# Cross-attention scores of the decoding samples, cut into four parts among the convolution's channels of an eight-core hybrid decoder layer

## The diff under test

The scores of a sample are computed in four parts, one behind each of the first four channels of its three tiles: multiply of key half 0, reduce of half 0, multiply of half 1, reduce of half 1. Keys are loaded in two halves with a semaphore each; q has a second pair of buffers (`rtl`, `vnw`), and values have a semaphore for each half. ScalarE casts the value halves behind its second and fourth channel, and takes the exponential behind its fifth. TensorE multiplies by the values after the gate tile that follows stage 2, and VectorE scales the result behind the next channel. The amount of arithmetic is unchanged, and so are the bytes loaded.

```diff
-        Kc, Vc, Vcb, QB = XF, [fv(t) for t in (WA[0], WA[1], WB[0], WB[1])], hnT2, [fv(KtG), fv(VtG)]
+        Kc, Vc, Vcb, QB = XF, [fv(t) for t in (WA[0], WA[1], WB[0], WB[1])], hnT2, [[fv(KtG), fv(VtG)], [fv(rtl), fv(vnw)]]
...
         def io_cache(E, b):
 
-            if b:
-                E.wait_ge("s_red", (b - 1, 1))
-            E.e.dma_start(out=Kc[:, :].rearrange("m (t d) -> m t d", d=D), in_=cmk[b].rearrange("(t m) d -> m t d", m=128)).then_inc(*K.to("s_kc", b, 16))
             for n in range(2):
-                E.e.dma_start(out=QB[n], in_=qmid[b:b + 1, n * 512:(n + 1) * 512].partition_broadcast(128)).then_inc(*K.to("s_q", (b, n), 16))
+                if b >= 2:
+                    E.wait_ge("s_red", (b - 2, 1))
+                E.e.dma_start(out=QB[b % 2][n], in_=qmid[b:b + 1, n * 512:(n + 1) * 512].partition_broadcast(128)).then_inc(*K.to(f"s_q{b % 2}", (b, n), 16))
+            for mt in range(2):
+                if b:
+                    E.wait_ge("s_red", (b - 1, mt))
+                E.e.dma_start(out=Kc[:, mt * D:(mt + 1) * D], in_=cmk[b][mt * 128:(mt + 1) * 128, :]).then_inc(*K.to(f"s_kc{mt}", b, 16))
             if b:
                 E.wait_ge("s_vcb", (b - 1, 3))
             for n in range(4):
-                E.e.dma_start(out=Vc[n], in_=cmv[b][n // 2 * 128:(n // 2 + 1) * 128, n % 2 * 512:(n % 2 + 1) * 512]).then_inc(*K.to("s_vc", (b, n), 16))
+                E.e.dma_start(out=Vc[n], in_=cmv[b][n // 2 * 128:(n // 2 + 1) * 128, n % 2 * 512:(n % 2 + 1) * 512]).then_inc(*K.to(f"s_vc{n // 2}", (b, n), 16))
...
-        def act_sxattn(E, b):
-            E.wait_ge("s_vc", (b, 3))
+        def act_svalues(E, b, half):
+            E.wait_ge(f"s_vc{half}", (b, half * 2 + 1))
             if b:
                 E.wait_ge("s_ov", b - 1)
-            for n in range(4):
+            for n in (half * 2, half * 2 + 1):
                 E.e.activation(out=Vcb[:, n * 512:(n + 1) * 512], in_=Vc[n], func=AF.Copy).then_inc(*K.to("s_vcb", (b, n)))
+
+        def act_sexp(E, b):
             E.wait_ge("s_red", (b, 1)); E.wait_ge("s_vcb", (b, 3))
             E.e.activation(out=Pm[:, :], in_=SCs[:, :], func=AF.Exp, scale=XHD ** -0.5).then_inc(*K.to("s_pm", b))
 
-        def dve_sscore(E, b):
-            E.wait_ge("s_q", (b, 1)); E.wait_ge("s_kc", b)
+        def dve_sscore(E, b, part):
+            mt = part // 2
+            E.wait_ge(f"s_q{b % 2}", (b, 1)); E.wait_ge(f"s_kc{mt}", b)
             if b:
                 E.wait_ge("s_pm", b - 1)
-            for n in range(4):
-                k = Kc[:, n * 512:(n + 1) * 512]
-                E.e.tensor_tensor(out=k, in0=k, in1=QB[n % 2], op=ALU.mult).then_inc(*K.to("s_pr", (b, n)))
-            for mt in range(2):
-                E.wait_ge("s_pr", (b, mt * 2 + 1))
-                E.e.tensor_reduce(out=SCs[:, mt * 4: mt * 4 + 4], in_=Kc[:, mt * D:(mt + 1) * D].rearrange("p (h d) -> p h d", d=XHD), axis=AXX,
-                                  op=ALU.add).then_inc(*K.to("s_red", (b, mt)))
+            if part % 2 == 0:
+                for n in range(2):
+                    k = Kc[:, mt * D + n * 512: mt * D + (n + 1) * 512]
+                    E.e.tensor_tensor(out=k, in0=k, in1=QB[b % 2][n], op=ALU.mult).then_inc(*K.to("s_pr", (b, mt * 2 + n)))
+                return
+            E.wait_ge("s_pr", (b, mt * 2 + 1))
+            E.e.tensor_reduce(out=SCs[:, mt * 4: mt * 4 + 4], in_=Kc[:, mt * D:(mt + 1) * D].rearrange("p (h d) -> p h d", d=XHD), axis=AXX,
+                              op=ALU.add).then_inc(*K.to("s_red", (b, mt)))
...
@@ pe_proj
-                if kind == "qkv":
-                    b, stage = at_tile(blk, o)
-                    if stage == 2:
-                        pe_soutput(E, b)
+                if kind == "qkv" and at_tile(blk, o)[1] == 2:
+                    ready.append(at_tile(blk, o)[0])
+                if ready and kind != "qkv":
+                    pe_soutput(E, ready.pop())
...
@@ act_proj
                         act_conv(E, blk, ch)
+                        b, stage = at_tile(blk, o)
+                        if b is not None and stage * CPT + j in (1, 3):
+                            if b == SEQS[blk][0]:
+                                E.wait_ge("fin", (blk - 2, NT - 1))
+                            act_svalues(E, b, stage)
+                        if b is not None and stage * CPT + j == 4:
+                            act_sexp(E, b)
...
-                if kind == "qkv" and at_tile(blk, o)[1] == 1:
-                    if at_tile(blk, o)[0] == SEQS[blk][0]:
-                        E.wait_ge("fin", (blk - 2, NT - 1))
-                    act_sxattn(E, at_tile(blk, o)[0])
...
@@ dve_proj
-                    b, stage = at_tile(blk, o)
-                    if stage == 0:
-                        dve_sscore(E, b)
-                    if stage == 2:
-                        dve_soutput(E, b)
+                        b, stage = at_tile(blk, o)
+                        if b is not None and stage < 2:
+                            dve_sscore(E, b, stage * CPT + j)
+                        if ready:
+                            dve_soutput(E, ready.pop())
+                        if stage == 2 and j == CPT - 1:
+                            ready.append(b)
+            if ready:
+                dve_soutput(E, ready.pop())
             dve_knorm(E, blk)
```

More of the change, by code:

```diff
@@ L1149, in pe_proj @@
             late = []
+            ready = []
             for kind, c0, ncols, o in PROJ_TILES:
```

## The computation

```python
def causal_conv(xc, buf, w):                      # prompt: 3072 channels, 4 taps
    t = xc.shape[1]
    full = jnp.concatenate([buf.astype(jnp.float32), xc], axis=1)
    out = full[:, 0:t] * w[0]
    for i in range(1, CONV_W):
        out = out + full[:, i:i + t] * w[i]
    return jax.nn.silu(out), full[:, t:]

def cross_attn(h, mk, mv, w_xq, w_xo):            # sample: t = 1, 256 memory rows, 4 heads of 256
    b, t, _ = h.shape
    q = (h @ w_xq).reshape(b, t, X_HEADS, X_HD).astype(jnp.float32)
    s = jnp.einsum('bthd,bmhd->bhtm', q, mk.astype(jnp.float32)) * (X_HD ** -0.5)
    p = jax.nn.softmax(s, axis=-1)
    o = jnp.einsum('bhtm,bmhd->bthd', p, mv.astype(jnp.float32)).reshape(b, t, D_MODEL)
    return o @ w_xo
```

## Where the time went without the edit

| quantity | before |
|---|---|
| time, median of 3 runs | 2956.42 us (2950.79 to 2977.09) |
| profiled execution | 2959.07 us |
| its span, core 5 (slowest) | 2957.3 us; the eight cores 2917.3 to 2957.3 us |
| mean granted TensorE clock of the cores | 0.837 to 0.848 |
| busy share of core 5 | PE 72%, VectorE 58%, ScalarE 44%, GpSimd 5% |
| TensorE's wait for `Pm` ahead of the samples' output (L979), whole span | 79.0 us in 16 waits, longest 6.9 |
| VectorE's wait for `CIN` ahead of a channel (L1310), whole span | 93.6 us in 42 waits |
| one scores multiply (128x512 f32, L1000); one reduce (128x1024 f32, L1003) | 0.685 us; 1.210 us |
| issue to landing of `cmv` in 1200 to 1340 us | `WA` 7.6 us, `WB` 9.3 us (median, 256 KB) |
| DMA share in 1282 to 1300 us | 1.00, at 322 GB/s |

### Its profile

The page is one execution under the profiler, slowest core; times in us unless marked ns, Lnnn a source line. Parts: engine busy times, 40 slices in busy tenths (PEclk is TensorE's granted clock), DMA queues, the critical chain, the costliest instruction groups (busy, mean ns, idle before and its releaser), DMA issues.

```text
span 2957.3 us, 57253 instructions; the slowest of 8 cores (2917.3 to 2957.3 us)
## 1 busy us (share of the span) xinstructions
PE 2114.7 (72%) x19157; PEld 1752.2 (59%) x19157; DVE 1715.6 (58%) x3570; ACT 1306.2 (44%) x3007; POOL 152.9 (5%) x281
## 2 busy tenths in 40 slices
PE   3755555676676969676867777776877696778677
PEld 2544444555465758565756666665756585657566
DVE  1434544655446665676567656666667656765632
ACT  1334454344422554365444553365436443654321
POOL 1100000000000000010001000000001000100000
PEclk8886665798796989788978898888989897889889
DMA  9896888297974726583457536672668265835445
GB/s 186 197 221 147 186 192 207 94 213 179 144 231 144 251 73 204 184 294 123 164 186 256 191 114 195 224 243 79 218 199 288 64 207 190 280 105 175 168 140 177
DMA packets 147402, 541.92 MB, mean 183 GB/s; under 512 B 18944, under 2 KB 21200, under 8 KB 146240
## 3 DMA queue, kind: packets, MB, share of 16 engines
q1 hardware_dynamic: 117648, 412.06, 42.1%
q0 software_dynamic: 29472, 126.19, 20.6%
HBM read 541.78 MB, written 75.83 MB: 209 GB/s over the span
## 4 chain that ended last, share of the span: by engine, by line
PE 44%; DVE 21%; DMA 16%; issue 10%; ACT 8%; DVEq 1%; SPq 0%; POOL 0%; ACTq 0%; POOLq 0%
PE PS L425 22%; DMA wslot<-scr 5%; PE PS L434 5%; PE PS L2043 5%; DVE tmpA_p L1313 2%; DMA wslot<-w_in 2%; DMA XF_p<-sgdn 2%; DMA scr<-wslot 2%; PE PS L1572 2%; PE PS L832 1%; DVE hnT_p L409 1%; DMA WB_p<-cmv 1%; PE PS L1573 1%; ACT xn_p L385 1%; DMA mkp<-OG_p 1%
## 5 line engine op out<-in xcount | busy, mean ns | idle before, releaser
L425 PE MATMUL PS<-hnT_p,wslot 128*128 128x256 bf16 x7424 | 968.4, 294 | 152.0 <-DMA wslot<-scr 50.5
L425 PEld LDWEIGHTS PS<-hnT_p,wslot 128*128 128x128 bf16 x7424 | 769.1, 105 | 308.1 <-issue 172.1
L1313 DVE SCALAR_TENSOR_TENSOR tmpA_p<-CIN_p,CF,tmpA_p 128x256 f32<-128x256 f32 x576 | 279.0, 484 | 62.5 <-DVE tmpA_p L1313 1.9
L2152 DVE TENSOR_TENSOR FA_p<-tmpA_p,PS 128x256 bf16<-128x256 f32 x176 | 73.0, 419 | 183.3 <-PE PS L425 120.4
L2043 PE MATMUL PS<-wslot,FA_p 128*128 128x256 bf16 x1408 | 163.5, 273 | 12.8 <-DVE FA_p L2152 6.9
L1572 PE MATMUL PS<-WA_p,WB_p 128*128 128x128 bf16 (+1 forms) x512 | 108.3, 268 | 74.0 <-ACT WA_p L1676 34.1
L2043 PEld LDWEIGHTS PS<-wslot,FA_p 128*128 128x128 bf16 x1408 | 135.9, 98 | 31.1 <-issue 15.8
L417 PE MATMUL PS<-CB,xn_p 128*128 128x128 bf16 x400 | 40.3, 281 | 135.0 <-DVE xn_p L400 134.9
L434 PE MATMUL PS<-wslot,FA_p 128*128 128x256 bf16 x1024 | 125.9, 274 | 15.2 <-DVE FA_p L1927 11.1
L2097 ACT ACTIVATE tmpA_p<-PS 128x256 f32<-128x256 f32 x176 | 66.6, 383 | 142.6 <-PE PS L425 141.9
L1261 ACT ACTIVATE QKVB_p<-tmpA_p 128x256 bf16<-128x256 f32 x192 | 79.7, 416 | 103.0 <-DVE tmpA_p L1313 101.8
(11 more groups left out here) (433 smaller groups left out, 4439.2 us busy)
## 6 DMA issues: line engine op xcount, KB each, us to landing
wslot<-scr SPq DMA_DIRECT2D x652, 512.0 KB, 4.9
wslot<-w_in POOLq DMA_DIRECT2D x36, 512.0 KB, 15.8
scr<-wslot SPq DMA_DIRECT2D x36, 512.0 KB, 12.0
XF_p<-cmk POOLq DMA_DIRECT2D x16, 1024.0 KB, 6.2
wslot<-scr SPq DMA_DIRECT2D x32, 384.0 KB, 5.1
ORX_p<-xp POOLq DMA_DIRECT2D x8, 1024.0 KB, 7.1
XF_p<-xp POOLq DMA_DIRECT2D x8, 1024.0 KB, 5.9
yp<-XF_p POOLq DMA_DIRECT2D x8, 1024.0 KB, 9.1
```

The lines of the kernel that those rows point to most:

```text
L425: ins = E.e.matmul(pb(b, ntok), lhsT=wv(t, k, ncols, j * 128, 128), rhs=src[:, k * ntok:(k + 1) * ntok], start=(k == 0), stop=(k == nk - 1))
L1313: E.e.scalar_tensor_tensor(out=CACC[r][:], in0=CIN[cc % 8][:, i:i + TB], scalar=cw[:, i * 24 + cc:i * 24 + cc + 1], in1=CACC[r][:], op0=AL ...
L2152: E.e.tensor_tensor(out=P.FA[:, c * P.tb:(c + 1) * P.tb], in0=P.tmpA[c % 4][:], in1=pb(K.bank(key), P.tb), op=ALU.mult).then_inc(*K.to("ff ...
```

## Timing with the edit

Change in run time: +0.64%.

The change makes the kernel slower: 2975.84 us against 2957.68 us for the kernel before (medians of 29 runs each), a ratio of 1.0064 with a 95% interval of 1.0052 to 1.0076, or about 19 us.

What follows compares the result with a forecast made beforehand. VectorE, not TensorE, was taken to bound the projections of blocks 3 to 7. Terms of +12, +8 and +2 us were summed to about +20, less something for overrating, giving 2972 us, range 2943 to 2994.

Steps and rivals of the forecast that it cites:

- The mechanism: Samples' exponential, blocks 3 to 7: it moves closer to VectorE's next need, leaving one channel in hand (2.04 us), not two.
- VectorE's pace bounds these blocks and TensorE's wait is slack: Projections of blocks 3 to 7: VectorE is the bound; TensorE's 79 us of waits for the exponential are mostly slack.
- VectorE's idle time, forecast at 1.7 us a sample: Behind each sample's last reduce: VectorE should idle about 1.7 us, against 0.9 us or less in most samples before.
- its chain of 3.7 us: ScalarE from last reduce: table load 1.28, exponential 0.2, load 1.28, SiLU 0.42, copy 0.39, about 3.7 us.
- 1 us more in each of three samples a block: Blocks 4 to 7: 1 us more VectorE idle time in each of 12 samples, +12 us.
- TensorE's last output in a block, which waits for two more channels, priced at +2 us a block: Blocks 4 to 7, projection's end: two more channels (+4.1), one tile less behind (-2), so +2 a block, +8.
- Block 3, priced at +2 us: Block 3: VectorE's added idle time is +2 us, its old idle time having been longer.
- Blocks 4 to 7, priced at +5 us each: Blocks 4 to 7: +12 us of VectorE idle time and +8 us from TensorE's later last output, over all four.
- Terms of 12, 8 and 2 us: Sample idle time in blocks 4 to 7 (+12), last output there (+8), block 3's idle time (+2).
- The strongest way to the other side: Even spread removes VectorE's CIN waits in all five blocks and block 3's late-value waits: 17 us, 2939 us; no separate chance.
- Its other half: Block 3: the waits for late values go, part of the 17 us gain; not priced separately.

## Afterwards

### Why the prediction was right, and where its steps were off

The forecast was 2972 us, some 16 us slower than the kernel before, and the change measured 2975.84 us against 2957.68 (ratio 1.0064). The mechanism was right. That the sum came so close is partly luck, since its terms were off to both sides, as told below.

**The main cause, shown.** ScalarE must change its table for the samples' exponential and change it back: 1.28 us, 0.21 us of exponential, 1.28 us, then the SiLU and the copy that VectorE's next channel needs, 3.64 us in all from the end of the last reduce. In the kernel before, where a gate tile stood in this chain too, it took 4.28 us, but VectorE had two copied channels (4.07 us) in hand behind the scores; with the exponential behind the fifth channel and the last reduce behind the fourth it has one (2.03 us), and stands idle 1.8 to 2.3 us at each of 16 samples instead of mostly 0.4 to 1.1. The number of table loads is the same, 113 in all and 16 at the exponential; their place is what changed. With the exponential alone put behind the sixth channel's copy the ratio to the kernel before fell from 1.0064 to 1.0013 (0.9993 to 1.0033); with the scores alone put back together, to 1.0011 (0.9997 to 1.0025). The stretch of five blocks that carry samples, 1317.1 us before and 1337.4 after the change (median of eight cores), was 1325.0 and 1324.7 in these two: by it the place of the loads makes some 12.5 of 20.3 us. With the exponential replaced by a copy, which needs no table, the changed kernel and the kernel before stood at 0.9964 and 0.9954, 0.10% apart; but there ScalarE also waits longer for the samples' values to be loaded (20.3 to 27.2 and 16.9 to 49.9 us on the eight cores, against at most 11.2 in the kernel before and the changed one as they are), so this pair supports the cause and doesn't prove it alone. What makes up the other 8 us of the stretch stays open. With the exponential behind the sixth channel 3.3 of them lie in block 3 and 2.6 in block 5.

The Trainium skill, in "ScalarE: Activation LUTs", section "What ACT_TABLE_LOAD costs", puts a table load at about 1283 ns, and the trace agrees (1283 ns for each of them). The page adds some 1380 ns of drain to every switch. At the first sample of block 3 in the changed kernel the second load starts at 1274.99 us, with the exponential's end, and the SiLU at 1276.29, so that this switch took 1.30 us; the measurement decides.

**That VectorE's pace bounds these blocks and TensorE's wait is slack: held.** TensorE's wait for the exponential was 79.0 us, which looks like the thing to gain. It became 104.8 us, with VectorE's work as it was and its idle time grown. VectorE's end of block 4's projection moved from 67.83 to 71.96 us after the first channel, +4.13, and its idle time there from 3.12 to 7.28, +4.16: the same amount.

**VectorE's idle time, forecast at 1.7 us a sample: right at samples that start a block, too small at most others.** At the first sample it is 1.79 us. At the second and third it is mostly 2.29, because a square of the key channel just treated (0.42 us) stands between the SiLU and the copy; the forecast left it out of the chain. The forecast also set its chain of 3.7 us against the two channels of the kernel before, which would have covered it; the gate tile that made it 4.28 us there was not in it. I counted 1 us more in each of three samples a block, and 1.4 to 1.5 it was (in block 4 from 0.41, 0.80 and 0.91 to 1.79, 2.29 and 2.29). On TensorE, which ends the projection, only the two before the last output count, with 2.87 us together in block 4 (1.79 + 2.29 less 0.41 + 0.80). Three times 1 us in the forecast and twice 1.4 in the trace nearly agree, which is luck.

**TensorE's last output in a block, which waits for two more channels, priced at +2 us a block: seen at TensorE's end, not in a time.** In block 4 it comes 4.07 us later by VectorE's pace, and from it to the end TensorE takes 20.26 us instead of 22.52: +1.8. With 2.9 for the two idle times and 0.2 for one more short wait that is the 4.9 us by which TensorE's end moved (69.45 to 74.31). When the exponential alone is put behind the sixth channel this term stays, and TensorE's end of block 4 is at 71.9 us after the first channel, 2.4 above the kernel before on core 5, of which 0.8 are idle times. Yet from block 4's first channel to block 5's that kernel took 310.8 us and the kernel before 311.0 (medians of eight cores). In the whole time what remained was 0.13%, and its interval reaches below 1, so this part is read from the trace and not shown by a time.

**Block 3, priced at +2 us: too small.** VectorE's idle time in its projection was 2.6 to 5.1 us on the eight cores before, and 8.6 on all after: +3.5 to +6.0. The forecast took 5.1, the longest, as the old idle time, and 1.7 us a sample as the new one. It also gave block 3 nothing for the last output, though TensorE ends the projection there too: 77.9 us after the first channel before, 83.4 after (medians of eight cores). To the first channel of block 4 it became 6.7 us more.

**Blocks 4 to 7, priced at +5 us each: too large.** TensorE's end of the projection did move by 4.5 to 5.2 us in each (medians of eight cores), but the next block's first channel came only 3.4 to 3.6 us later, and VectorE's end in block 7 3.7. Over a microsecond of TensorE's delay is taken up between the projection and the next block; what takes it up stays open.

**The sum.** Terms of 12, 8 and 2 us made 22, which I rounded down to 16 over the median; the five-block stretch grew by 20.3 us (median of eight cores), and the time by 0.64% or 19 us. Block 3's 6.7 us in place of 2 and some 14 in place of 20 in the four others make nearly the same sum, by luck. The strongest way to the other side, that the even spread takes VectorE's waits for copied channels away and wins 17 us, didn't come: those waits rose from 93.6 to 109.4 us over the span. Its other half, ScalarE's waits for late values, was small: 1.6 to 11.2 us on the eight cores before, 0.4 to 4.8 after.

### What to carry to other kernels

A table switch on ScalarE costs little while its neighbours have work in hand, so count, at the place where it stands, what the waiting engine still has in its buffers, and compare that with the whole chain from the last input to the next product. Cutting a piece of work into parts between other pieces lets its result come later; whatever depends on it with a long latency must move back too, or its latency comes out from behind its cover. A large wait of an engine that isn't the bound (79 us here) is no sum that can be won.

### What the runs showed of the hardware that I had not expected

- With the 16 table loads at the exponential and the loads back taken out, even the kernel before was 0.46% faster (0.9954, interval 0.9931 to 0.9978), 13.6 us, or 0.85 us a sample, where the loads take 2.56 us a sample. That is no clean price of the loads: ScalarE's wait for the samples' values grew from at most 11.2 us on a core to between 16.9 and 49.9, so the next limit took part of the gain.
- A reduce right behind the multiply whose result it reads costs VectorE a little. With the four parts one behind the other (two multiplies, a reduce, twice) its time in block 4 without idle time is 65.9 us, against 64.7 with four multiplies and two reduces (70.02 less 4.15, and 67.83 less 3.12). With the parts between channels it is 64.7 again (71.96 less 7.28). The reduce behind its multiply starts 0.79 us after it (1592.70 to 1593.49), where the kernel before has 0.60 (1593.30 to 1593.90); six such reduces a block make 1.1 us.
